# An identity made on the chip, ungated weight loads, and a reordered start in a streaming encoder kernel

**Profiler page.** The page is one execution under the profiler, slowest core; times in us unless marked ns, Lnnn a source line. Parts: engine busy times, 40 slices in busy tenths (PEclk is TensorE's granted clock), DMA queues, the critical chain, the costliest instruction groups (busy, mean ns, idle before and its releaser), DMA issues.

```text
span 837.9 us, 12970 instructions; the slowest of 8 cores (834.2 to 837.9 us)
## 1 busy us (share of the span) xinstructions
PE 798.5 (95%) x3959; PEld 389.4 (46%) x4032; DVE 496.4 (59%) x813; ACT 270.9 (32%) x454; POOL 111.7 (13%) x277
## 2 busy tenths in 40 slices
PE   4879899998999999999999999999999999999996
PEld 2645446743444444444444444444444444444442
DVE  3557734576564665557554765557654856466445
ACT  3322323234232424233332424142423423242322
POOL 2372001131011101020002101020102001110001
PEclk9989999999999999999999999999999999999998
DMA  8769990663013321414032502413051501320302
GB/s 217 138 93 178 171 223 3 115 225 115 1 38 114 111 90 27 126 51 152 1 65 87 181 22 31 122 75 126 12 120 40 182 2 39 113 101 1 103 1 100
DMA packets 50949, 77.74 MB, mean 93 GB/s; under 512 B 33257, under 2 KB 33385, under 8 KB 50626
## 3 DMA queue, kind: packets, MB, share of 16 engines
q1 hardware_dynamic: 45710, 61.43, 24.7%
q0 software_dynamic: 4560, 13.76, 10.3%
q10 hardware_dynamic: 612, 1.72, 0.7%
HBM read 64.82 MB, written 18.50 MB: 99 GB/s over the span
## 4 chain that ended last, share of the span: by engine, by line
PE 79%; DVE 9%; issue 6%; DMA 2%; POOL 1%; ACT 1%; DVEq 0%; POOLq 0%; ACTq 0%
PE ps L353 64%; PE ps L539 14%; DVE tmp L438 5%; DMA Win<-w_in 1%; PE ps L494 1%; POOL stats L301 1%; DMA packs<-pack 1%; DVE pa L445 1%; ACT junk L555 1%; DVE fa L463 1%; DVE stats L383 1%; DVE carry L456 0%; DVE tmp L427 0%; DVE xr L551 0%; DVEq L106 0%
## 5 line engine op out<-in xcount | busy, mean ns | idle before, releaser
L353 PE MATMUL ps<-hT,Win 128*128 128x512 bf16 (+1 forms) x2255 | 490.8, 369 | 4.5 <-DVE n_buf L389 1.1
L353 PEld LDWEIGHTS ps<-hT,Win 128*128 128x128 bf16 x2304 | 225.6, 99 | 240.7 <-issue 4.9
L526 DVE TENSOR_TENSOR tmp<-ps,tmp 128x512 f32<-128x512 f32 (+1 forms) x72 | 47.6, 661 | 140.3 <-PE ps L353 132.7
L299 POOL TENSOR_SCALAR stats<-stats 128x1 f32<-128x1 f32 (+1 forms) x103 | 22.3, 217 | 679.5 <-ACT junk L309 348.3
L539 PE MATMUL ps<-Wo,mg 128*128 128x512 bf16 x499 | 110.5, 379 | 0.7
L518 ACT ACTIVATE tmp<-ps 128x512 f32<-128x512 f32 (+1 forms) x72 | 41.3, 574 | 145.5 <-PE ps L353 139.3
L539 PEld LDWEIGHTS ps<-Wo,mg 128*128 128x128 bf16 x512 | 50.0, 98 | 60.3
L551 DVE TENSOR_TENSOR xr<-ps,xr 128x512 f32<-128x512 f32 x68 | 46.7, 689 | 45.1 <-PE ps L539 40.3
L438 DVE TENSOR_TENSOR tmp<-tmp 128x512 f32<-128x512 f32 (+9 forms) x90 | 60.2, 669 | 10.1 <-DVE tmp L438 0.9
L353 PE MATMUL ps<-fa,Wa 128*128 128x512 bf16 x250 | 64.9, 379 | 0.8 <-DVE fa L463 0.5
L353 PE MATMUL ps<-s_bf,Wb 128*128 128x512 bf16 x252 | 65.0, 379 | 0.2
(11 more groups left out here) (97 smaller groups left out, 504.8 us busy)
## 6 DMA issues: line engine op xcount, KB each, us to landing
xr<-xp SPq DMA_DIRECT2D x62, 512.0 KB, 7.6
yp<-xr SPq DMA_DIRECT2D x32, 512.0 KB, 2.8
Win<-w_in POOLq DMA_DIRECT2D x18, 512.0 KB, 14.9
Wo<-w_o POOLq DMA_DIRECT2D x2, 1024.0 KB, 41.4
xr<-xs SPq DMA_DIRECT2D x3, 512.0 KB, 9.8
xr<-xp ACTq DMA_DIRECT2D x2, 512.0 KB, 11.3
Wa<-w_a POOLq DMA_DIRECT2D x4, 256.0 KB, 35.4
Wb<-w_b POOLq DMA_DIRECT2D x4, 256.0 KB, 36.6
```

The source lines that it names most:

```text
L353: ins = e.matmul(out=bank[:, 0:cols_n], lhsT=l, rhs=r, start=(i == 0), stop=(i == n - 1))
L526: S.add("dve", lambda e: e.tensor_tensor(out=sa[:, 0:T], in0=ya[:, 0:T], in1=sa[:, 0:T], op=ALU.mult), [kya, ksa], [ksa])
```

**Old kernel.**

| what | before |
|---|---|
| median of 3 runs | 839.31 us (838.39 to 839.56) |
| profiled execution, its own time | 839.4 us |
| its span on the slowest core (core 2) | 837.9 us |
| spans of all cores | 834.2 to 837.9 us |
| TensorE (PE) busy | 798.5 us, 95% of the span |
| VectorE (DVE) busy | 496.4 us, 59% |
| ScalarE (ACT) busy | 270.9 us, 32% |
| GpSimd (POOL) busy | 111.7 us, 13% |

**Computes.**

```python
h = rmsnorm(x, norm_g)
a, g_a, u, v, g_b, r_a, r_b = split(h @ w_in)         # widths 512 x5, 1024 x2
# branch A: trailing-window means (2, 4, 8, 16 rows on four groups of 128 channels) minus a
pa = pool_mix(a, prev_15_rows, pos0)
pa = einsum('blgc,gcd->blgd', pa, w_pool) * pool_scale
y_a = (silu(g_a) * pa) @ w_a
# branch B: layer norm of v over 512 channels, then a masked 128x128 mixing of positions per group
v_hat = layernorm(v, ln_g, ln_b)
y_b = (silu(g_b) * (u * (w_s_masked @ v_hat + b_s))) @ w_b
merged = sigmoid(r_a) * y_a + sigmoid(r_b) * y_b
y = rmsnorm(x + merged @ w_o, final_g)
# also returned: the last 15 rows of a (prompt and sample), and v_hat of the sample
```

**Change tried.** The identity is no longer loaded but made by GpSimd from a tile of ones. The loads of the weights for v don't wait for anything. Sub-tiles 0, 1 and 3 of x go by SyncE's queue, sub-tile 2 and the first of the sample by ScalarE's, after the first square; the halo rows, the sample's second sub-tile and the small vectors follow on SyncE's queue. The normalisation of v is split into statistics and application, and the application of one sub-tile is put behind the statistics of the next; the sample's application goes from VectorE to ScalarE. The sample's window sums and the copies of its 15 rows go from VectorE to GpSimd. The sample's rows of v, the loads of `w_o` and the sample's state rows are recorded later, within stage M.

```diff
-        pack = sb("packs", [P, P + 16], F32)
-        identf = pack[:, 0:P]
+        identf = sb("identf", [P, P], F32)
-        cols = pack[:, P:P + 16]
+        cols = sb("cols", [P, 16], F32)
...
         def v_norm(t, s, bank, bk, dve=False):
+            v_stats(t, s, bank, bk, dve)()
+
+        def v_stats(t, s, bank, bk, dve=False):
...
-            if dve:
-                S.add("dve", lambda e: e.tensor_scalar(out=t.n[:, s, :], in0=bank[:, :], scalar1=rstd, scalar2=nmr,
-                                                       op0=ALU.mult, op1=ALU.add), [bk, krs, knm], [t.kn[s]])
...
+            def apply():
+                if dve:
+                    S.add("dve", lambda e: e.tensor_scalar(out=t.n[:, s, :], in0=bank[:, :], scalar1=rstd, scalar2=nmr,
+                                                           op0=ALU.mult, op1=ALU.add), [bk, krs, knm], [t.kn[s]])
...
+            return apply
...
-                S.add("dve", lambda e: e.tensor_copy(out=tv(sl, 0, H, True), in_=tg), [("tails", g)], [ksl])
+                S.add("pool", lambda e: e.tensor_copy(out=tv(sl, 0, H, True), in_=tg), [("tails", g)], [ksl])
...
+            eng = "pool" if t.sample else "dve"
             for i in range(g + 1):
...
-                S.add("dve", lambda e, dst=dst, src=src, lo=lo, k=k: e.tensor_tensor(
+                S.add(eng, lambda e, dst=dst, src=src, lo=lo, k=k: e.tensor_tensor(
...
-                S.add("dve", lambda e: e.tensor_copy(out=tg, in_=tv(sl, L - H, L, True)), [ksl], [("tails", g)])
+                S.add("pool", lambda e: e.tensor_copy(out=tg, in_=tv(sl, L - H, L, True)), [ksl], [("tails", g)])
...
-        dma("act", pack[:, 0:P + 13], pack_d[:, :], [], ["identf", "cols"], "c")
-        x0.append(load_x_sub(t0, 1, (), "act"))
+        x0.append(load_x_sub(t0, 1))
...
-        dma("act", kx["h"][0][0:H, :], xh_d[:, :], [], ["wo_h"], "c", "loadxh")
-        load_win(C_V, ["identf"])
+        load_win(C_V)
         load_win(C_V + 256)
...
+        S.add("pool", lambda e: e.affine_select(out=identf[:, :], in_=ones[:, :], pattern=[[1, P]],
+                                                compare_op=ALU.is_equal, fill=0.0, base=0, channel_multiplier=-1),
+              ["ones"], ["identf"])
...
-        x0.append(load_x_sub(t0, 2))
-        x0.append(load_x_sub(t0, 3, (), "act"))
-        xsk = [load_x_sub(t1, 0)]
-        dma("act", kx["s1"][0], xs_d[P:2 * P, :], [], ["wo_x"], "c", "loadx")
+        x0.append(load_x_sub(t0, 3))
+        dma("sp", kx["h"][0][0:H, :], xh_d[:, :], [], ["wo_h"], "c", "loadxh")
+        dma("sp", kx["s1"][0], xs_d[P:2 * P, :], [], ["wo_x"], "c", "loadx")
+        dma("sp", cols[:, 0:13], vecs_d[:, :], [], ["cols"], "c")
...
-        def start_norm(i):
-            v_norm(*subs[i], *vb[i], True)
+        def start_stats(i):
+            return v_stats(*subs[i], *vb[i], i < 4)
...
         pk = start_square(0)
+        xk[2] = load_x_sub(t0, 2, (), "act")
+        xk[4] = load_x_sub(t1, 0, (), "act")
...
-        start_norm(0)
+        n0 = start_stats(0)
...
-        start_norm(1)
+        n1 = start_stats(1)
+        n0()
         c = start_xpose(5, xi)
-        xih = prep_scale(prep_square("h", H))
         eb0 = gb_mm(t0, 0)
-        start_norm(2)
+        n2 = start_stats(2)
+        n1()
         c()
         start_v(4)
+        xih = prep_scale(prep_square("h", H))
+        n3 = start_stats(3)
+        n2()
         eb1 = gb_mm(t0, 1)
-        start_norm(3)
         start_v(5)
         load_weights(1)
         transpose_pe(xih, hTh[:, :, :], "hTh", H)()
+        n4 = start_stats(4)
+        n3()
+        n4()
+        n5 = start_stats(5)
         early[(t0, 0)] = gb_act(t0, *eb0)
         early[(t0, 1)] = gb_act(t0, *eb1)
-        start_norm(4)
-        start_norm(5)
+        n5()
+        load_weights(4)
         load_weights(4)
         make_invc()
...
             spread_tails()
+            make_invc()
             load_weights(len(order))
+
+        def late():
             v_rows_out(t1)
             for h in range(2):
                 load_block(Wo, wo_d, "Wo", h, kwo[h])
+            state_rows(tails, [("tails", g) for g in range(4)], 64,
+                       [(sg * H + 1, sps_d[sg * 15:(sg + 1) * 15, :]) for sg in range(4)])
...
-        stage_M(t0, None, None, pend, lambda: state_rows(
-            tails, [("tails", g) for g in range(4)], 64,
-            [(sg * H + 1, sps_d[sg * 15:(sg + 1) * 15, :]) for sg in range(4)]))
+        stage_M(t0, None, None, pend, late)
```

More of the change, by code:

```diff
@@ L137, in build_program @@
     cp_d = din("cp", [60, DP])
-    pack_d = din("pack", [P, P + 13])
+    vecs_d = din("vecs", [P, 13])
     ng_d = din("norm_g", [1, D])
@@ L387, in v_norm @@
                                                     op0=ALU.mult, op1=ALU.mult), [kmv, krs], [knm])
-            if dve:
-                S.add("dve", lambda e: e.tensor_scalar(out=t.n[:, s, :], in0=bank[:, :], scalar1=rstd, scalar2=nmr,
-                                                       op0=ALU.mult, op1=ALU.add), [bk, krs, knm], [t.kn[s]])
[L391 to L398, removed]
+            def apply():
+                if dve:
+                    S.add("dve", lambda e: e.tensor_scalar(out=t.n[:, s, :], in0=bank[:, :], scalar1=rstd, scalar2=nmr,
+                                                           op0=ALU.mult, op1=ALU.add), [bk, krs, knm], [t.kn[s]])
+                else:
+                    S.add("act", lambda e: e.activation(out=t.n[:, s, :], in_=bank[:, :], func=AF.Identity,
+                                                        scale=rstd, bias=nmr), [bk, krs, knm], [t.kn[s]])
+                if t.sample:
+                    n32, kn32 = Wof[:, s * DP:(s + 1) * DP], ("wo_n", s)
+                    S.add("act", lambda e: e.activation(out=n32, in_=bank[:, :], func=AF.Identity, scale=rstd,
+                                                        bias=nmr), [bk, krs, knm, "wo_x", t.kn[s]], [kn32])
+                    t.n32.append((s, n32, kn32))
+            return apply
         lnr = Wof[:, 2048:3072]
@@ L721, in build_program @@
         subs = [(t0, s) for s in range(4)] + [(t1, s) for s in range(2)]
-        xk = x0 + xsk + ["s1"]
+        xk = [x0[0], x0[1], None, x0[2], None, "s1"]
         vb = {}
@@ L745, in build_program @@
         pk = start_square(0)
-        S.add("act", lambda e: e.activation(out=identb[:, :], in_=identf, func=AF.Copy), ["identf"], ["identb"])
+        xk[2] = load_x_sub(t0, 2, (), "act")
+        xk[4] = load_x_sub(t1, 0, (), "act")
+        S.add("act", lambda e: e.activation(out=identb[:, :], in_=identf[:, :], func=AF.Copy), ["identf"], ["identb"])
         c = start_xpose(0, prep_scale(pk))
@@ L951 @@
         first = np.full((P, 1), 1.0 if hf == 0 else 0.0, np.float32)
-        m["pack"] = np.ascontiguousarray(np.concatenate([np.eye(P, dtype=np.float32), vec_cols, first], axis=1))
+        m["vecs"] = np.ascontiguousarray(np.concatenate([vec_cols, first], axis=1))
         in_maps.append(m)
```

**Outcome.** The kernel now needs 0.62% less time.

The changed kernel takes 833.26 us (median of 4 runs, 832.76 to 834.15), against 839.31 us for the kernel before in the same comparison. The recorded ratio is 0.9938, with a 95% interval of 0.9926 to 0.9951, so it is faster by 0.5 to 0.7%; the ratio stands for 5.2 us, and the two medians differ by 6.05. Executions in which cores ran in the chip's slower state (857.81 us once for the kernel before here, 926 to 992 us five times in the later runs) are left out of every median and ratio. The profiled run took 833.35 us; its spans are 829.7 to 831.8 us, and the slowest core is core 7 (before it was core 2).

What follows compares the result with a forecast made beforehand. The prediction took TensorE, busy for 95% of the span, as the bound. Start (4 to 5 us), normalisation (4) and stage A (1 to 2) summed to about 10.5 us, giving 828.8 us, range 824.5 to 834.0.

Steps and rivals of the forecast that it cites:

- the interleaved normalisation of v: Normalisation of v: overlapping six sub-tiles frees up to 10 us of VectorE's chain; counted 4 us, partly the clock sinking at 50.
- The earlier start: Start of the kernel: v weights no longer wait behind the packed identity, their load begins at about 1.5 us; counted 4 to 5 us.
- the 7.6 us of earlier issue: Start: the v weights' load is issued 7.6 us earlier, not all kept because it shares full DMA engines with x.
- its strongest way to a slower kernel: Start and stage A: late x tiles and VectorE stalling behind GpSimd's sums eat all gains, near 843 us; chance of slower 0.06.
- The move of the sample's sums to GpSimd: Stage A: VectorE loses the sample's ten sums, 2.15 us of them in the last group; counted 1 to 2 us.
- The price of a sum: Stage A: GpSimd needs an estimated 0.8 us per sample sum, from 1.45 us for one operation on 128x512.
- no change beyond the first 100 us: Later tiles: nothing in the diff touches their loop, so only the first 100 us can move.

**Why the direction was right and the gain only about half of the forecast.**

**The main cause of the measured gain is the interleaved normalisation of v.** With statistics and application of each sub-tile put back together, the sample's applications back on VectorE and the last two back behind the first gate activations, and everything else of the change kept, the kernel takes as long as before: ratio 1.000 (0.9988 to 1.0012), where the whole change has 0.9938 (0.9926 to 0.9951). What each of the three is worth by itself wasn't measured. VectorE stood idle for 1.6 to 1.7 us before each of six applications, waiting for GpSimd's scale. Interleaved, it works on the next statistics in that time. On the mean core the time from the first statistics to the first position mixing fell from 25.06 to 21.35 us. Behind it the clock of TensorE stays at full speed (2.4 GHz) between 50 and 60 us, where it had been 0.66 to 0.83 on all cores, that is, at 1.2 GHz for a part of it; before it fell, TensorE had stood idle for 2.88 us there. With the clock, the time from position mixing to stage A fell from 15.45 to 13.49 us. Core by core it follows the clock: 15.85 to 16.30 us on the three cores at 0.66, 14.92 to 15.15 on the five at 0.83, and 13.46 to 13.50 on all cores at 1.00. Together that is 5.7 us; the prediction had 4 for it. The reason was right and the term too small, because the clock was counted as a part of the 4 us and not beside it.

**The earlier start, forecast at 4 to 5 us, gave nothing: first statistics of v at 27.76 us before and 28.02 after.** The step that failed is the one that took the weights for the last thing that the start waits for. They did land early, and the first v matmul moved from 20.37 to 13.70 us. But TensorE executes its list in order, and behind the first half of a v matmul group it next has to transpose sub-tile 2 of x. That load was now issued only at 6.06 us, behind the first square on ScalarE, and took 12.16 us to land, so TensorE stood for 6.14 us and the third transposition came at 21.82 us, as before (22.03). The prediction took about 3 us off the 7.6 us of earlier issue for the shared DMA engines, but it had late x tiles only in its strongest way to a slower kernel and not in the sum. With this one load issued at the start, the third transposition came at 17.96 us, the first statistics at 23.95, and the kernel took 830.46 us, a ratio of 0.9902: the start then gives 3.8 us. The DMA engines were full (busy share 0.98 from 10 to 20 us in the changed kernel), so an earlier load for one costs another: the first v matmul then came at 15.37. The Trainium skill, page "DMA: Bandwidth & Descriptors", section "Issuing engines are not separate DMA queues", says that transfers started by different engines run on the same 16 DMA engines and interleave. The trace agrees: the earlier x load, on ScalarE's queue, put the start on the weights, which go by GpSimd's, back by 1.67 us, and a load of 512 KB on ScalarE's own queue needed 12.16 us in the changed kernel, while the first, issued at 1.06 us, needed 4.86.

**The move of the sample's sums to GpSimd, forecast at 1 to 2 us, cost 0.8 us on the mean core.** Stage A took 31.33 us before, 32.14 with the move, and 31.33 again with the sums put back on VectorE. The price of a sum was forecast well: 0.8 us by estimate, 0.61 to 1.00 measured. What failed is the step from it to the time, that VectorE's own sums and GpSimd's would run beside each other. Two things stood against that. First, the temporary buffers are a ring of ten, shared by all engines. In the last group GpSimd's second sum has to write a buffer that VectorE reads in finishing the group before, and VectorE comes to that only after its own four sums. While all this ran on VectorE the order cost nothing; across two engines it became a wait of 1.53 us on GpSimd and then one of 2.62 us on VectorE. With buffers of their own for GpSimd's sums the wait fell to 0.56 us, stage A to 31.01 us, and the time to 830.18 us, a ratio of 0.9899 (over half of that gain is the clock behind stage A, as told below). Second, the engines hold each other up while both read two operands from SBUF: VectorE's subtraction took 1.01 us beside a sum of GpSimd and 0.69 without. The Trainium skill, page "SBUF — State Buffer", section "Who interferes with whom", says that a VectorE instruction with two SBUF inputs and a GpSimd instruction that reads SBUF share a read port, and the second waits until the first has finished. The trace agrees: the small correction on 16 columns took 0.66 us beside a sum and 0.17 in the kernel before.

**The sum.** Forecast were 10.5 us from three terms. On the mean core they measured -0.3 (start), 5.7 (normalisation and clock) and -0.8 (stage A), and with the rest of the kernel, which took 735.84 us before and 735.91 after, that makes 4.5. In the profiled runs the slowest core gained 6.1 us, since it stood 2.5 us above the mean before and 0.9 after. Those 1.6 us are luck of one execution: before, core 2 came to stage M 1.0 us later than the mean, and behind an idle time of TensorE of 2.71 us (1.79 to 2.05 on the seven others) its clock was 0.72 between 197 and 203 us, where the others had 1.00.

**The rest of the kernel, and what stays open.** The prediction counted on no change beyond the first 100 us. The rest did take as long as before, but from two changes that cancel. In the 6 us from the first matmul of stage M the clock was 0.72 to 0.76 on all eight cores of the changed kernel and 1.00 on seven of eight in the kernel before. With the sums back on VectorE, where seven cores had the low clock, the one at 1.00 was 1.6 to 1.8 us faster to the end than they; so the low clock costs about 1.7 us. With the one x load issued at the start two cores escaped it, with the normalisation put back three, and they were faster by as much. On the other side, with the clock at 1.00, seven cores with buffers of their own for GpSimd's sums took 734.03 to 734.12 us from stage M to the end, and the six undisturbed cores of the kernel before 735.3 to 735.5. TensorE's waits for VectorE's copy of the rows carried to the next tile (L456 before, L461 changed) add up to 4.8 to 5.1 us per core in the kernel before and to 3.8 in the changed one. Cores at 1.00 take 734.1 to 734.4 us without the interleaving, and with the sums on VectorE, too, so neither of these is what shortened the waits; the identity and the later loads weren't tested each by itself. Why the clock falls in one case and not in another also stays open: just ahead of stage M TensorE was idle for 1.95 to 2.04 us on every core of the kernel before, of which one had the low clock, and for as long with the sums back on VectorE, where seven had it; the changed kernel has 2.29 to 2.38 us and the low clock on all cores, with buffers of their own for GpSimd's sums it is 1.17 to 1.26 us and 1.00 on all. So the clock goes with the idle time, but not with that alone.

**What to carry to other kernels.**

When a load stops being the last thing that a stage waits for, look up in the order of the in-order engine what it needs next, and when that is issued: here an unhurried load of x took all of 6.7 us that the weights had gained. When work moves from one engine to another, list the buffers that it shares with the old one: waits that program order had made free become waits between engines, and a ring of buffers is where they hide. A chain of short steps that goes between two engines and back is worth interleaving even if each step is below one microsecond. And where a run's cores differ, compare them: the price of the low clock was read from one core that escaped it.

**What the runs showed of the hardware.**

The clock paid back more than was counted: in the stretch from 50 to 60 us it was 0.66 or 0.83 on every core of the kernel before, where TensorE had stood idle for 2.9 us, and 1.00 on every core when that hole was closed. In the 6 us behind the start of stage M a clock of 0.72 cost about 1.7 us, read from cores of one execution. VectorE's instruction on 16 columns went from 0.17 to 0.66 us when a sum on GpSimd started just ahead of it, so an operation moved to GpSimd isn't free for VectorE even when nothing waits for its result. The identity made on GpSimd took 0.31 us.
